# Two-layer hybrid attention and MoE block: second layer's modulation in the first layer's combining stage, latent attention in another order, layer 0 projections as three rounded products

## The chip, the cores and the metric

One core of a Trainium2 chip runs the whole program in one launch. The metric is the device time in microseconds (us), as the median of several executions. Differences are given against the kernel before. Five engines work side by side, each through its own list of instructions: TensorE (PE), VectorE (DVE), ScalarE (ACT), GpSimd (POOL) and SyncE (SP), which here only issues transfers. They wait for each other on semaphores.

## What is computed

A stream x of 1024 tokens and a context of 256 tokens, both 1024 wide, pass two layers (cut from the reference):

```python
mod   = silu(c)     @ ada_w[i] + ada_b[i]        # 6 x 1024 values for the stream
mod_c = silu(c_ctx) @ ada_w[i] + ada_b[i]        # and for the context
h, hc = modulate(x, sh_m, sc_m), modulate(xc, csh_m, csc_m)   # h = x * (1 + scale) + shift
# layer 0: 16-head window attention, 4 key/value heads, rotary, sink
q, k, v = split(h @ win_w_in, [1024, 1024 + 256])
# layer 1: latent attention, 16 heads
c_q, c_kv, k_rope = split(h @ mla_w_in, [512, 768])
q  = rms_norm(c_q)  @ w_uq      # heads of 64 + 32 rotated
kv = rms_norm(c_kv) @ w_ukv     # heads of 64 + 64
y  = softmax(q @ k.T * scale) @ v @ w_out        # 1280 keys for 1024 queries
x  = layer_norm(alpha * x + g_m * y)
y  = hier_moe(modulate(x, sh_f, sc_f))           # 32 experts, top 2 inside the top group
x  = layer_norm(alpha * x + g_f * y)             # layer 0 does the same for the context
```

All inputs are float32. `ada_w` has 1024 x 6144 values for each layer.

## The kernel before

The program is a row of stages. Each ends before the next begins, as its engines meet at the end of a block.

**Modulation** (`stage_mods`, L249 to L329) makes the 6144 values of both layers for stream and context. The weights come in 24 pieces of 2 MB (12 for each layer) through six buffers, issued by SP (L280). For each piece TensorE makes 8 products of 512 columns (L327); the stationary operand has two columns, silu(c) and silu(c_ctx), and the four outputs lie on four strips of the array. After four pieces VectorE adds the bias (L312), ACT issues the stores to the scratch tensor `mod` (L298).

**Transposed input** (`stage_transposed`, L333 on): ten tiles of 128 tokens. SP loads a tile (L361), TensorE transposes it (L378), and ACT (L392) and DVE (L409) each scale and shift half of it into `hT`, float32. Tiles are double buffered.

**Layer 0 projections** (`stage_window_qkv`, L420 on): ten chunks of 128 output columns of q and k. Each chunk is 8 contraction steps over 512, 512 and 256 tokens (L476), all float32, then two rotary products (L482). Afterwards come the values: ten token tiles, 8 steps of 256 columns each (L491). ACT copies results out, POOL multiplies by the cosine (L524), DVE by the sine and adds (L536, L542).

**Window attention, output projection, routing and experts** of layer 0 follow and are not touched.

**Combining** (`stage_combine`, L2169 on) runs for ten tiles in layer 0 and eight in layer 1. POOL gathers two expert rows for each token (L2213), ACT scales one (L2234), and DVE adds the other, gates, adds the residual (L2267, L2270, L2272) and takes the statistics (L2274 to L2278). ACT normalises (L2244), DVE and POOL apply gain and bias (L2259, L2225), SP loads x (L2197) and stores the result (L2200). All tiles are double buffered. TensorE does nothing here.

**Latent attention** (`stage_latent_attention`, L1081 on) has 16 steps, each for 2 heads and 512 queries. A step has 20 positions; at each one TensorE scores one chunk of 128 keys for one head (`chunk`, L1273 to L1275, three rounded products) and ACT takes the exponential (L1379). Woven between are the pieces of the next step: four parts of its query projection (`project_q`, L1233), eight `unit`s that score 128 queries against all keys to find the maximum (L1249, read by DVE's `maximum`, L1436), `rows` (L1260), and of this step the ten `mix` products with the values (L1282) and of the step before the `denominators` (L1294). The order is written out by hand in the tables `UNIT_AT`, `ROWS_AT`, `MIX_AT`, `TAIL_AT`. After every other step the keys of the next pair are projected (`project_k`, L1220). On DVE, `turn` rotates the projected query of head j (L1416 to L1418), `finish` is the reciprocal of the denominators and a product (L1442, L1447), `rest_q` and `rest_k` are the remainders of a rounded operand (L1424, L1430). DVE's order in a step is turn 0, finish, turn 1, rest_q 0, maximum, and so on. The first `unit` needs both heads turned.

## Time and profile before

| | us |
|---|---|
| median of 3 runs | 3921.26 |
| lowest, highest | 3915.81, 3925.36 |
| the profiled execution, its own time | 3916.49 |
| its span, first to last instruction | 3914.6 |

| engine | busy us | share |
|---|---|---|
| TensorE products | 3189.4 | 81% |
| TensorE weight loads | 1515.6 | 39% |
| VectorE | 1131.1 | 29% |
| ScalarE | 763.8 | 20% |
| GpSimd | 673.8 | 17% |

A float32 product leaves two records in the profile, a rounded (`fp32r`) one a single record. A record's length holds the drain of the array, so the time that a product takes is read from the distance between starts. A record's wait is written as idle time of its engine with the instruction that ended it.

### The profile page before, as it was taken

The numbers are of one execution on the slowest core, as the hardware profiler recorded it, in microseconds if no ns is written. First come the engines' busy times: TensorE is split into PE (matmuls) and PEld (weight loads), VectorE is DVE, ScalarE is ACT, GpSimd is POOL, SyncE is SP. The second block draws the span as 40 slices with busy tenths as digits, with TensorE's granted clock in tenths as the row PEclk, the third lists the DMA queues.
The fourth block names the chain that finished last, engine by engine and source line by source line (L and its number), as shares of the span: only waits on it lengthen the run. The fifth ranks groups of instructions, "written<-read, shape, count | busy, mean of one in ns | idle before, by whom it ended". The sixth has DMA issues, their size and how long they took to land. (4 is left out here: it accounts for less than half of the span.)

```text
span 3914.6 us, 37663 instructions
## 1 busy us (share of the span) xinstructions
PE 3189.4 (81%) x13602; PEld 1515.6 (39%) x13602; DVE 1131.1 (29%) x1745; ACT 763.8 (20%) x1332; POOL 673.8 (17%) x534
## 2 busy tenths in 40 slices
PE   3499799988838999996097888888897839999990
PEld 0255566654423333332053444444443413333330
DVE  0211244432350000002722444454442340000006
ACT  0100222221101111111223333333331101111112
POOL 0011000001110000001400344444452200000004
PEclk7699899989959999998598899999998959999995
DMA  9621232234219999984610000000004249999955
GB/s 385 252 70 55 56 104 97 79 125 158 86 38 393 365 391 386 357 335 156 216 35 18 9 11 11 11 11 11 10 6 155 91 179 387 385 380 391 371 196 191
DMA packets 180552, 681.38 MB, mean 174 GB/s; under 512 B 40944, under 2 KB 67824, under 8 KB 157648
## 3 DMA queue, kind: packets, MB, share of 16 engines
q1 hardware_dynamic: 149696, 607.60, 40.2%
q0 software_dynamic: 13104, 37.76, 2.7%
q10 hardware_dynamic: 17584, 33.77, 2.4%
q8 instruction: 106, 1.74, 0.2%
q14 instruction: 62, 0.51, 0.0%
HBM read 588.00 MB, written 106.27 MB: 177 GB/s over the span
## 5 line engine op out<-in xcount | busy, mean ns | idle before, releaser
L2013 PE MATMUL moe_ps_g<-moe_wgu,moe_xT 128*64 128x512 f32 x3456 | 790.7, 600 | 11.8 <-DMA moe_wgu<-in_moe_w_up 9.6
L2013 PEld LDWEIGHTS moe_ps_g<-moe_wgu,moe_xT 128*64 128x64 f32 x3456 | 240.5, 138 | 466.4 <-issue 463.4
L2036 PE MATMUL moe_ps_y<-moe_wd,moe_aT 128*64 128x512 f32 x1728 | 391.8, 595 | 1.0 <-DVE moe_aT L2147 1.0
L1190 POOL TENSOR_TENSOR mla_acc<-mla_acc,mla_probs 128x512 f32<-128x512 f32 x256 | 325.2, 1280 | 243.2 <-ACT mla_probs L1379 242.4
L1379 ACT ACTIVATE mla_probs<-mla_ps_b 128x512 f32<-128x512 f32 x320 | 189.8, 596 | 385.9 <-PE mla_ps_b L1275 376.7
L2147 DVE COPY moe_aT<-moe_ps_a 128x256 f32<-128x256 f32 x108 | 45.9, 425 | 754.5 <-PE moe_ps_a L2023 754.5
L1436 DVE TENSOR_REDUCE mla_top<-mla_ps_a 128x1 f32<-128x1280 f32 x128 | 190.9, 1491 | 180.2 <-PE mla_ps_a L1249 180.2
L1977 POOL DMA_INDIRECT moe_rows<-scratch_h,ff_tokens x55 | 54.7, 994 | 1081.8 <-PE moe_ps_x L2000 1057.2
L2036 PEld LDWEIGHTS moe_ps_y<-moe_wd,moe_aT 128*64 128x64 f32 x1728 | 119.4, 137 | 224.1 <-issue 216.4
L1249 PE MATMUL mla_ps_a<-mla_k_hi,mla_q_hi 96*128 96x512 f32 (+1 forms) x384 | 110.1, 398 | 96.9 <-DVE mla_q_raw L1418 54.8
L1282 PE MATMUL mla_ps_o<-mla_probs,mla_v_all 128*64 128x512 f32 x640 | 187.8, 669 | 0.0
L2097 ACT ACTIVATE moe_silu<-moe_ps_g 128x256 f32<-128x256 f32 x108 | 41.5, 384 | 747.7 <-PE moe_ps_g L2013 747.7
L476 PE MATMUL qkv_ps_ps<-layer_qkv_hT,qkv_w 128*128 128x512 f32 (+1 forms) x480 | 176.2, 527 | 13.5 <-DMA qkv_w<-in_win_w_in 13.5
L716 PE MATMUL wat_ps_b<-wat_q,wat_k 128*128 128x512 f32 x336 | 178.7, 625 | 5.3 <-DVE wat_q L823 5.2
L2141 DVE TENSOR_TENSOR moe_act_up<-moe_silu,moe_ps_g 128x256 f32<-128x256 f32 x108 | 45.5, 421 | 437.8 <-ACT moe_silu L2097 437.8
L1273 PE MATMUL mla_ps_b<-mla_q_hi,mla_k_hi 97*128 97x512 f32 x320 | 170.8, 534 | 0.0
L730 PE MATMUL wat_ps_o<-layer_v_all,wat_probs 128*128 x1344 | 168.3, 271 | 2.5 <-DVE wat_outs L836 2.3
L1613 PE MATMUL out_ps_y<-out_w,out_oT 128*128 128x512 f32 x320 | 153.2, 640 | 19.5 <-ACT out_oT L1646 9.4
L730 PEld LDWEIGHTS wat_ps_o<-layer_v_all,wat_probs 128*128 128x128 f32 x1344 | 164.0, 193 | 9.6 <-issue 8.7
L789 ACT ACTIVATE wat_probs<-wat_ps_b 128x512 f32<-128x512 f32 x168 | 100.4, 598 | 280.5 <-PE wat_ps_b L716 167.9
L816 DVE TENSOR_REDUCE wat_raw<-wat_ps_a 128x1 f32<-128x640 f32 (+2 forms) x160 | 111.4, 716 | 143.4 <-PE wat_ps_a L695 143.1
L1613 PE MATMUL out_ps_y<-out_w,out_o 128*128 128x512 f32 x256 | 118.3, 622 | 25.2 <-DMA out_w<-in_mla_w_out 23.7
(258 smaller groups left out, 3705.2 us busy)
## 6 DMA issues: line engine op xcount, KB each, us to landing
moe_wgu<-in_moe_w_gate SPq DMA_DIRECT2D x64, 2048.0 KB, 12.6
moe_wgu<-in_moe_w_up SPq DMA_DIRECT2D x64, 2048.0 KB, 17.5
moe_wd<-in_moe_w_down SPq DMA_DIRECT2D x64, 2048.0 KB, 13.3
mods_w<-in_ada_w SPq DMA_DIRECT2D x24, 2048.0 KB, 27.7
scratch_y<-moe_y ACTq DMA_DIRECT2D x216, 128.0 KB, 7.6
scratch_y<-wat_zeros SPq DMA_DIRECT2D x14, 1024.0 KB, 4.3
scratch_y<-wat_zeros SPq DMA_DIRECT2D x26, 512.0 KB, 2.7
out_x<-scratch_x SPq DMA_DIRECT2D x18, 512.0 KB, 4.7
```

Of the source, the lines that this page charges most:

```text
L476: last = nc.tensor.matmul(ps[n][:, 0:size], w[b][:, k, :], hT[:, k, at:at + size], start=(k == 0), stop=(k == KD - 1))
L716: last = nc.tensor.matmul(ps_b[n % 2][:, :], k[b][:, t * P:(t + 1) * P], q[b][:, :, blk * P:(blk + 1) * P], start=True, stop=mask is None)
L730: last = nc.tensor.matmul(ps_o[:, h * VW:(h + 1) * VW], probs[s % 2][:, c, h * P:(h + 1) * P], v_all[:, t, bass.ds(2 * i + b, 1), :].rearr ...
L816: nc.vector.tensor_reduce(raw[:, h:h + 1], ps_a[h % 2][:, at:BANK + CTX], AX, ALU.max).then_inc(max_ready, 1)
L1190: nc.gpsimd.tensor_tensor(sum_at[:, :], sum_at[:, :], probs[:, here, j, :], ALU.add).then_inc(added[j], 1)
L1273: nc.tensor.matmul(ps_b[j][:, :], kh[:, at], qh[:, :], start=True, stop=False)
L1282: last = nc.tensor.matmul(ps_o[s % 2][j * B_V:(j + 1) * B_V, :], v_all[:, c, 2 * (s // 2) + j, :], probs[:, (CH * s + c) % RING, j, :], st ...
L1379: nc.scalar.activation(probs[:, n % RING, j, :], ps_b[j][:, :], ACT.Exp, scale=B_SCALE).then_inc(exp_done, 1)
L1436: nc.vector.tensor_reduce(top[:, 4 * j + u:4 * j + u + 1], ps_a[:, 0:TALL], AX, ALU.max).then_inc(max_ready, 1)
L1613: last = nc.tensor.matmul(ps_y[:, n * BANK:(n + 1) * BANK], turned_o[:, k, :], w[:, k, n * BANK:(n + 1) * BANK], start=(k == 0), stop=(k = ...
L2013: last = nc.tensor.matmul(ps_g[n % 2][s * UNIT:(s + 1) * UNIT, :], xT[m % 2][:, k, at:at + UNIT], wgu[b][:, :, k, s * HALF:(s + 1) * HALF] ...
L2036: last = nc.tensor.matmul(ps_y[s * UNIT:(s + 1) * UNIT, (n % 2) * BANK:(n % 2 + 1) * BANK], aT[n % 2][:, j, s_a * UNIT:(s_a + 1) * UNIT], ...
```

## The change

It has four parts.

1. `stage_mods` makes layer 0 only: 12 pieces. The silu values go to a tile that lives through the program and has 32 columns, 30 of them zero. `stage_combine` of layer 0 makes layer 1's values: ACT issues five of the 12 pieces as its first instructions, SP the other seven, one in each turn t of its loop from 2 to 8, after the tile's store. TensorE makes the products, now over all 128 output partitions. DVE adds the bias in one instruction for each four pieces, before tiles 5 and 9 and at the end. SP also loads the bias rows (8 small transfers) at t = 1, behind a wait for a memset on POOL, and stores the sums at t = 7, 11 and the end.
2. `stage_transposed` writes the tile to a float32 buffer, ACT rounds it to `hT_hi`, DVE subtracts to get `hT_lo`. The constant tables are loaded before this stage and not after.
3. In `stage_window_qkv` each float32 product becomes three rounded ones, hi by hi, hi by lo, lo by hi. ACT rounds the weights and DVE makes their remainder, one chunk ahead.
4. Latent attention: DVE turns both heads ahead of `finish`; `project_q` moves from positions 1 to 4 to positions 0 to 3; units, mixes and rows move; the second `rows` goes to position 0 of the next step.

The diff, cut to its core:

```diff
+QUADS, MOD_COLS, MOD_KP, MOD_M = 3, 4 * BANK, 2, 32
+def mod_products(nc, n, ps, s_col, tile):
+    piece = n % MOD_PIECES
+    for kk in range(MOD_KP):
+        k = piece * MOD_KP + kk
+        for j in range(4):
+            last = nc.tensor.matmul(ps[32 * j:32 * j + MOD_M, :], s_col[:, :, k], tile[:, kk, j * BANK:(j + 1) * BANK],
+                                    start=(k == 0), stop=(k == KD - 1))
+    return last
...
@@ stage_transposed, act
-                        last = nc.scalar.activation(hT[:, k, bass.ds((i * 2 + b) * P, P)], ps[b][:, k * P:(k + 1) * P],
+                        last = nc.scalar.activation(h[b][:, k, :], ps[b][:, k * P:(k + 1) * P],
...
+                    act.wait_ge(ps_free_a[b], i + 2)
+                    act.wait_ge(ps_free_v[b], i + 2)
+                    nc.scalar.activation(hT_hi[:, :, bass.ds((i * 2 + b) * P, P)], h[b][:, :, :], ACT.Copy).then_inc(h_rounded[b], 1)
@@ stage_transposed, dve
+                    dve.wait_ge(h_rounded[b], i + 1)
+                    tile = bass.ds((i * 2 + b) * P, P)
+                    nc.vector.tensor_tensor(hT_lo[:, :, tile], h[b][:, :, :], hT_hi[:, :, tile], ALU.subtract).then_inc(h_split[b], 1)
@@ stage_window_qkv, pe
-                                last = nc.tensor.matmul(ps[n][:, 0:size], w[b][:, k, :], hT[:, k, at:at + size],
-                                                        start=(k == 0), stop=(k == KD - 1))
+                                nc.tensor.matmul(ps[n][:, 0:size], w_hi[b][:, k, :], hT_hi[:, k, at:at + size], start=(k == 0), stop=False)
+                                nc.tensor.matmul(ps[n][:, 0:size], w_hi[b][:, k, :], hT_lo[:, k, at:at + size], start=False, stop=False)
+                                last = nc.tensor.matmul(ps[n][:, 0:size], w_lo[b][:, k, :], hT_hi[:, k, at:at + size], start=False, stop=(k == KD - 1))
@@ stage_latent_attention
-    UNIT_AT = {6: (0, 0), 8: (0, 1), 9: (0, 2), 11: (0, 3), 12: (1, 0), 14: (1, 1), 15: (1, 2), 17: (1, 3)}
-    ROWS_AT = {13: 0, 19: 1}
-    MIX_AT = {6: 0, **{2 * c + 5: c for c in range(1, 8)}}
-    TAIL_AT = {0: 8, 1: 9}
+    UNIT_AT = {6: (0, 0), 9: (0, 1), 10: (0, 2), 11: (0, 3), 13: (1, 0), 14: (1, 1), 16: (1, 2), 18: (1, 3)}
+    ROWS_AT = 13
+    MIX_AT = {5: 0, 7: 1, 8: 2, 10: 3, 11: 4, 13: 5, 14: 6, 16: 7, 18: 8}
@@ stage_latent_attention, pe
                         chunk(s, i // 2, i % 2)
-                        if s and i in TAIL_AT:
-                            mix(s - 1, TAIL_AT[i])
+                        if s and i == 0:
+                            rows(s, 1)
+                        if nxt and i < 4:
+                            project_q(s + 1, i // 2, i % 2)
+                        if s and i == 0:
+                            mix(s - 1, CH - 1)
                         if s and i == DENOM_AT:
                             denominators(s - 1)
-                        if nxt and 1 <= i <= 4:
-                            project_q(s + 1, (i - 1) // 2, (i - 1) % 2)
+                        if i in MIX_AT:
+                            mix(s, MIX_AT[i])
                         if nxt and i in UNIT_AT:
                             unit(s + 1, *UNIT_AT[i])
-                        if i in MIX_AT:
-                            mix(s, MIX_AT[i])
@@ stage_latent_attention, dve
                         turn(z, 0)
+                        turn(z, 1)
                     if s:
                         finish(s - 1)
                     if nxt:
-                        turn(z, 1)
+                        maximum(z, 0, 0)
                         rest_q(z, 0)
-                        maximum(z, 0, 0)
-                        rest_q(z, 1)
                         maximum(z, 0, 1)
                         maximum(z, 0, 2)
+                        rest_q(z, 1)
@@ stage_combine, sync
+                    if ahead and t == 1:
+                        sp.wait_ge(mod_zeroed, 1)
...
+                    if ahead and 2 <= t < 2 + QUADS * MOD_PIECES - MOD_BUFS:
+                        n = MOD_BUFS + t - 2
+                        sp.wait_ge(mod_used, n - MOD_BUFS + 1)
+                        load_mod_piece(io, sp, 1, n, mod_w[n % MOD_BUFS]).then_inc(mod_in[n % MOD_BUFS], 16)
@@ stage_combine, act
+                if ahead:
+                    for n in range(MOD_BUFS):
+                        load_mod_piece(io, act, 1, n, mod_w[n]).then_inc(mod_in[n], 16)
```

## Rows read from the trace of the kernel before

**Rows 1.** Busy time by stretch; columns in the first line.

```profile
core 0: us, PE busy (x) PEld busy (x) DVE busy (x) ACT busy (x) POOL busy (x), PEclk, DMA share, GB/s
...
1820.00:1938.00 118.00, 3.65 (x16) 1.06 (x16) 82.81 (x101) 26.99 (x33) 55.84 (x30) 0.54 0.56 200
...
1840.00:1850.00 10.00, 0.00 (x0) 0.00 (x0) 6.00 (x8) 3.78 (x4) 3.67 (x3) 0.50 1.00 374
...
2230.00:2884.00 654.00, 578.85 (x2053) 284.83 (x2051) 324.67 (x250) 232.01 (x391) 301.77 (x259) 0.95 0.03 10
...
2384.00:2390.00 6.00, 5.44 (x15) 2.04 (x16) 3.18 (x4) 1.23 (x2) 0.46 (x1) 0.72 0.01 3
```

**Rows 2.** Timeline: the bias sums that end layer 0's and layer 1's modulation.

```profile
85.07 2.84 DVE L312 TENSOR_TENSOR mods_rows<-mods_ps_ps,mods_bias 2x512 f32<-2x512 f32 x4 [16.15 <-PE mods_ps_ps L327]
...
145.86 2.84 DVE L312 TENSOR_TENSOR mods_rows<-mods_ps_ps,mods_bias 2x512 f32<-2x512 f32 x4 [16.99 <-PE mods_ps_ps L327]
```

**Rows 3.** Timeline: VectorE's halves of the first and the tenth transposed tile.

```profile
159.98 1.37 DVE L409 TENSOR_SCALAR layer_qkv_hT<-tr_ps_ps,tr_scale,tr_shift 128x128 f32 x4 [4.45 <-PE tr_ps_ps L378]
...
185.25 1.36 DVE L409 TENSOR_SCALAR layer_qkv_hT<-tr_ps_ps,tr_scale,tr_shift 128x128 f32<-128x128 f32 x4 [1.74 <-PE tr_ps_ps L378]
```

**Rows 4.** Timeline of TensorE: float32 value products, then rounded products.

```profile
390.46 34.70 PE L491 MATMUL qkv_ps_ps<-qkv_wv,layer_qkv_hT 128*128 128x256 f32 x160
...
595.66 0.36 PE L695 MATMUL wat_ps_a<-wat_k_round,wat_q_round 128*128 128x256 f32 x1
595.86 0.34 PE L689 MATMUL wat_ps_a<-wat_k_round,wat_q_round 128*128 128x384 f32 x1
...
2307.63 0.39 PE L1273 MATMUL mla_ps_b<-mla_q_hi,mla_k_hi 97*128 97x512 f32 x1
2307.86 0.39 PE L1274 MATMUL mla_ps_b<-mla_q_lo,mla_k_hi 96*128 96x512 f32 x1
```

**Rows 5.** Groups by form: count, busy us, mean ns, idle before.

```profile
L1436 DVE TENSOR_REDUCE mla_top<-mla_ps_a 128x1 f32<-128x1280 f32 x128 | 190.9, 1491 | 180.2 <-PE mla_ps_a L1249 180.2
...
L1282 PE MATMUL mla_ps_o<-mla_probs,mla_v_all 128*64 128x512 f32 x640 | 187.8, 669 | 0.0
...
L1233 PE MATMUL mla_ps_a<-layer_cqT,mla_wq 128*128 128x512 f32 x256 | 123.1, 604 | 0.0
...
L1442 DVE RECIPROCAL mla_inv<-mla_ps_m 128x512 f32<-128x512 f32 x16 | 53.7, 3358 | 29.0 <-PE mla_ps_m L1294 28.6
...
L1416 DVE TENSOR_TENSOR mla_q_cos<-mla_ps_a,layer_rope_b 32x512 f32<-32x512 f32 x32 | 22.0, 688 | 258.0 <-PE mla_ps_a L1233 257.6
...
L1418 DVE TENSOR_TENSOR mla_q_raw<-mla_q_cos,mla_q_sin 32x512 f32<-32x512 f32 x32 | 41.8, 1307 | 1.1
...
L1350 ACT ACTIVATE mla_k_hi<-layer_kT 96x1280 fp32r<-96x1280 f32 x16 | 20.0, 1258 | 0.0
...
L542 DVE TENSOR_TENSOR qkv_out<-qkv_rawcos,qkv_rotsin 128x1024 f32<-128x1024 f32 x10 | 12.3, 1226 | 1.9 <-DVE qkv_rotsin L536 1.4
```

**Rows 6.** Timeline of layer 0's combining: POOL's last step of two tiles.

```profile
1865.57 3.32 POOL L2225 TENSOR_TENSOR mix_xo<-mix_xg,mix_ln_b 128x1024 f32<-128x1024 f32 x1 [2.39 <-DVE mix_xg L2259]
...
1874.43 3.32 POOL L2225 TENSOR_TENSOR mix_xo<-mix_xg,mix_ln_b 128x1024 f32<-128x1024 f32 x1 [2.39 <-DVE mix_xg L2259]
```

**Rows 7.** TensorE's waits, 2230 to 2884 us: total us, times, longest.

```profile
PE mla_ps_a L1249 <- DVE mla_q_raw L1418: 48.1, 13, 3.9
PE mla_ps_a L1249 <- DVE mla_top L1436: 26.1, 33, 0.9
```

**Rows 8.** Timeline: first unit in step 0, then in a later step.

```profile
2184.71 0.82 PE L1249 MATMUL mla_ps_a<-mla_k_hi,mla_q_hi 96*128 96x512 f32 x3 [0.92 <-DVE mla_q_raw L1418]
2185.46 1.08 PE L1282 MATMUL mla_ps_o<-mla_probs,mla_v_all 128*64 128x512 f32 x4
...
2384.56 0.91 PE L1249 MATMUL mla_ps_a<-mla_k_hi,mla_q_hi 96*128 96x512 f32 x3 [3.47 <-DVE mla_q_raw L1418]
2385.40 1.98 PE L1282 MATMUL mla_ps_o<-mla_probs,mla_v_all 128*64 128x512 f32 x4
```

More of the change, by code:

```diff
@@ L304, in _ @@
                 dve.wait_ge(bias_in, 128)
-                for u in range(2 * QUADS):
-                    l, quad = divmod(u, QUADS)
-                    dve.wait_ge(used, PIECES * (u + 1))
+                for u in range(QUADS):
+                    dve.wait_ge(used, MOD_PIECES * (u + 1))
                     if u >= 2:
@@ new lines, in turn @@
+                def turn(i, b):
+                    dve.wait_ge(out_ready[b], i + 1)
+                    for n in range(2):
+                        dve.wait_ge(rot_full[n], 2 * i + b + 3)
+                        nc.vector.tensor_tensor(rotsin[b][:, n * BANK:(n + 1) * BANK], ps_rot[n][:, :],
+                                                sin[:, n * BANK:(n + 1) * BANK], ALU.mult).then_inc(rotsin_ready[n], 1)
+                    for n in range(2):
+                        dve.wait_ge(rotsin_ready[n], 2 * i + b + 2)
+                    dve.wait_ge(cos_ready[b], i + 2)
+                    dve.wait_ge(stored[b], 16 * i + 16)
+                    nc.vector.tensor_tensor(out[b][:, 0:SEQ], rawcos[b][:, :], rotsin[b][:, :], ALU.add).then_inc(out_ready[b], 1)
@@ L546, in stage_window_attention @@
+                for b in range(2):
+                    rest_w(0, b)
+                with dve.Fori(0, PAIRS - 1) as i:
+                    for b in range(2):
+                        turn(i, b)
+                        rest_w(i + 1, b)
+                dve.wait_ge(wv_rounded, 1)
+                nc.vector.tensor_tensor(wv_lo[:, :, :], wv[:, :, :], wv_hi[:, :, :], ALU.subtract).then_inc(wv_split, 1)
+                for b in range(2):
+                    turn(PAIRS - 1, b)
 def stage_window_attention(nc, io, dr, const, v_all):
@@ L1474, in _ @@
                     if nxt:
-                        maximum(z, 0, 3)
-                        maximum(z, 1, 0)
                         maximum(z, 1, 1)
@@ L2165, in _, with stage_combine @@
                 spilled(dve, spill)
-def stage_combine(nc, io, dr, const, layer, tiles, weights, slots, out):
+def stage_combine(nc, io, dr, const, layer, tiles, weights, slots, out, s_col):
     with Stage(nc, f"mix{layer}") as st:
@@ L2186, in stage_combine @@
         ROWS_IN = 16 * (2 + kinds)
+        MOD_BUFS = 5
+        MOD_SUM_AT, MOD_STORE_AT = {5: 0, 9: 1}, {7: 0, 11: 1}
+        ahead = layer == 0
+        if ahead:
+            mod_w = [st.sb(f"mod_w{b}", [P, MOD_KP, MOD_COLS]) for b in range(MOD_BUFS)]
+            mod_bias = st.sb("mod_bias", [P, QUADS, BANK])
+            mod_rows = st.sb("mod_rows", [P, QUADS, BANK])
+            mod_ps = [st.ps(f"mod{b}", [P, BANK]) for b in range(QUADS)]
+            mod_in = st.sems("mod_in", MOD_BUFS)
+            mod_zeroed, mod_bias_in, mod_used, mod_summed, mod_stored = (
+                st.sem(n) for n in ("mod_zeroed", "mod_bias_in", "mod_used", "mod_summed", "mod_stored"))
         with nc.Block() as block:
@@ L2217, in _ @@
                     gather(t)
+                if ahead:
+                    nc.gpsimd.memset(mod_bias[:, :, :], 0.0).then_inc(mod_zeroed, 1)
                 pool.wait_ge(rows_in, ROWS_IN)
@@ L2263, in _ @@
                     s, b, n = t // NT_X, t % 2, 16 * (t // 2) + 16
+                    if ahead and t in MOD_SUM_AT:
+                        mod_sum(MOD_SUM_AT[t])
                     own = Chain(dve, summing, SUM * t)
@@ L2332, in feed_forward @@
                 stage_experts(nc, io, dr, const, layer, tiles, block_info, tokens)
-                stage_combine(nc, io, dr, const, layer, tiles, weights, slots, out)
+                stage_combine(nc, io, dr, const, layer, tiles, weights, slots, out, s_col)
         with Stage(nc, "layer0") as l0:
```

205 lines of the change are left out of this document (122 added, 83 removed).

## The prediction

> **What bounds the kernel now.** I read the page first: TensorE is busy for 3189 of the span's 3914.6 us, 81%, so a change pays where it takes TensorE's work or waits out, or shortens a stretch in which TensorE has nothing to do. Then the busy time by stretch [rows 1], which shows that the stages have different limits. The modulation stage is a stream of weights: its sums appear when the pieces have landed, at 85.07 us for layer 0 and 145.86 us for layer 1 [rows 2]. The transposed stage moves at 2.81 us a tile (nine tiles between 159.98 and 185.25) [rows 3]. The projections are bound by TensorE. In layer 0's combining VectorE is busy for 82.8 of the 118 us of its window, a tile takes 8.86 us, TensorE idles and the DMA engines are busy for 0.56 of the time [rows 1, 6]. In latent attention TensorE waits, above all for VectorE, and its granted clock is 0.95 [rows 1, 7].
>
> **Part 1a, half of the modulation leaves the front.** Twelve of 24 pieces go. Both layers' sums end the same way, so the gain is the distance of the two rows, 145.86 - 85.07 = **-60.8 us**, or 5.07 us a piece [rows 2]. The 32 instead of 2 stationary columns change the loads only; a piece's products have 5 us for themselves. This term I hold for firm within 2 us.
>
> **Part 1b, the same pieces in the combining stage.** What moves there: 12 loads of 2 MB (five issued by ACT ahead of its first scaling, seven by SP between a store and the next x load), 96 products on an idle TensorE, a memset on POOL, eight bias loads and twelve small stores on SP's queue, three additions on VectorE. The transfers decide. The window has 0.56 x 118 = 66 us of DMA work [rows 1], some 6 us of it for rows loaded once, so 6 us a tile. A tile that also carries a piece needs 6 + 5.07 = 11.1 us of DMA against the 8.86 us that it takes now [rows 6]: seven tiles times 2.2 gives 15.6 us. The five pieces at the front are 25 us of DMA work, while the stage's first gathers, gate rows and x tiles run: these already fill the DMA engines (1.00 from 1840 to 1850) [rows 1]. I take 12 us of delay for the first tile and 6 us more before the backlog is gone. Sum **+34 us**. Lower bound: all idle DMA time is used, 0.44 x 118 = 52 us, and 61 - 52 = 9 remain. Upper bound: nothing overlaps, 61. I take the middle because the front has no idle DMA time and the last two tiles no piece. SP's waits (for the memset, for used pieces, for the sums) stand ahead of the next x load and store; each x load has about a tile of slack, so they cost nothing as long as the pieces are consumed on time, and a tile each if not. VectorE's three additions are 2 us, inside the DMA time except the last, under 1 us.
>
> The Trainium skill's page "DMA: Bandwidth & Descriptors" (Rules for kernel authors) speaks against this part: spreading transfers over SP, ACT and GpSimd brings no bandwidth, as all run on the same 16 DMA engines. The 1.00 from 1840 to 1850 us is of that kind [rows 1]. By the rule taken strictly the whole 61 would be paid in any stretch that is already full, which is the rival C below.
>
> **Part 2, transposed tiles in two halves.** To a tile on VectorE are added a wait for ACT's rounding and a subtraction. ACT's rounding of 1280 columns is 1.258 us, so 1.0 for 1024; VectorE's operation over 1024 columns with two inputs is 1.23 us [rows 5]. VectorE's own half takes 1.37 [rows 3]. It can't start the next tile before the subtraction, and ACT can't round before VectorE's half: 1.37 + 1.0 + 1.23 and three handovers (my estimate, 0.1 each) give 3.9 us a tile instead of 2.81. TensorE, ACT's scaling and the x loads lie beside it. Ten tiles to the end of the last: 39 against 26.6, **+12 us**. Bounds: 5 (if the handovers vanish and the engines interleave better) and 20 (if the rounded output of VectorE is slow).
>
> **Part 3, three rounded products for one of float32.** A float32 product of 256 columns leaves two records: 34.70/160 = 0.217 us each, so 0.43, and 0.87 for 512 columns. Rounded products of 512 columns start 0.23 apart [rows 4]. For 256 columns no row has a run of them: half of 0.23 is 0.12, and the one at 595.66 holds the engine 0.20 before a product of another form [rows 4]. I take 0.13, since a run of equal forms is nearer to the first, and keep 0.20 as the bound. One contraction step of a chunk costs 2.17 now and 3 x (0.23 + 0.23 + 0.13) = 1.77 then; 80 of them gain 32. Values: 80 x (0.43 - 0.39) gains 3. Ahead of the first product come a rounding and a subtraction, +2.5. Later ones lie one chunk (over 14 us) ahead of their use, on ACT and VectorE, which are mostly idle here; cover gone, they would cost 2.3 a chunk. SP's load now waits for the remainder instead of the products of the chunk before, no later than it does now. Sum **-33 us**, with 0.20 for the narrow products +1.
>
> **Part 4, latent attention.** Thirteen steps fill the 654 us from 2230 to 2884, 50.3 each. In a step TensorE waits 3.7 us for the second turned head (48.1/13) and 2.0 for maxima (26.1/13) [rows 7]. The long wait has a second price: the mix that follows takes 1.98 instead of 1.08, and the granted clock of that stretch is 0.72; after the 0.92 us wait of step 0, where no `finish` stands between the turns, it does take 1.08 [rows 1, 8]. Over the window the clock's loss is 0.05 x 50.3 = 2.5 us a step. Without any of these a step takes 42.1.
> Now the new order. A chunk is 3 x 0.23 = 0.7, a mix about 1.0 to 1.2 (187.8/160), a projection part about 1.9 (123.1/64) [rows 5]. From the last projection part (position 3) to the first unit (6) stand three chunks and a mix, 3.1 us; the second turn takes two operations of 0.69 and one of 1.31 in the mean, 2.7 in all, which I let range from 2.2 to 3.3 [rows 5]. Wait 0 to 0.4: 0.2. But `finish` now stands ahead of the first maximum: 3.36 for the reciprocal, 0.7 for a product like the turn's, and the maximum's 1.49 make 5.6 us after the turn [rows 5], while TensorE has the unit, three chunks and two mixes, 4.7 to 4.9. Wait about 0.7 at the second unit. Units 2, 3 and 5 follow after 1.7 us of work, as long as a maximum takes with its handover: 0.1. The seventh and eighth mix come one chunk after their exponential: 0.4 together. In every other step `rest_k` stands among the later maxima: 1.6, so 0.8. The last unit is now at 18: `rows` waits 0.4 or, every other step, `project_k` waits 1.0; together 0.7 in the mean. Sum about 2.8, all waits of under 2 us, which I take to leave the clock up as the 0.92 did. A step takes 44.9 and gains 5.4; 14 steps (the thirteen and one at the end) gain 76: **-76 us**. Bounds: 35 (the clock's loss stays, and one more us of wait) to 95.
>
> **The sum** against the profiled execution's 3916.5: -60.8 + 34 + 12 - 33 - 76 = -124, so 3792.7. The median of the runs shown is 4.8 above it, which I add: **3797 us**.
>
> **Rivals.** Everything under 0.2% (8 us) counts as no change, about what a measurement of this kernel can tell.
> B, the stall in latent attention only moves: `finish` holds the first maximum longer than I reckon, the second unit waits 2 us or more, and the clock still falls. For it: the copies and roundings on ACT and POOL's additions also lengthen VectorE's turn (mean 1.31 against about 0.7 for its like) [rows 5]. Against it: step 0 [rows 8]. Price 14 x (2.5 + 0.5) = 42: 3839.
> C, the combining stage pays every piece: gathers, x and pieces queue on engines already at 1.00 at its start [rows 1], and SP's x loads stand behind the pieces. Price 61 - 34 = 27: 3824. Against it: 52 us of idle DMA time.
> D, the narrow rounded products are bound by their weight loads and take 0.20 [rows 4]: 34 us more, 3831.
> E, better than reckoned: combining at its lower bound, and the remaining waits half as long: 3752 to 3775, say 3764.
> F, slower than before: the rounded products are granted the low clock level. They are 80 x 3 x (1280 + 256) = 368,640 columns, 154 us at one column a cycle of 2.4 GHz and twice that at 1.2. Price +154: 3951. It decides from four fifths of the stage at the low level (124/154). Against it: the same kind of product in latent attention starts every 0.23 us at full clock [rows 4], for it only that no run of 1,000 of them is shown.
>
> **How the numbers follow.** Forecast 0.60, B 0.15, C 0.12, D 0.07, E 0.04, F 0.02. The forecast's own bounds, mostly the combining stage's 25 us either way and latent attention's 15, make it 3770 to 3825; B, C and D reach above, so the range is **3768 to 3842**. Faster 0.97, F gives 0.02 slower, and 0.01 is left for several of them at once ending within 0.2%.
>
> **What would show it.** The modulation stage ends near 85 us. VectorE's halves in the transposed stage start 3.9 us apart. Products of L476's successors start 0.23 and 0.13 apart at a granted clock of 1.00. In combining the DMA share is near 1 until the ninth tile and tiles are 10 to 12 us apart. In latent attention the waits for `q_raw` are under 0.5 us, those for `top` grow, a step is 45 us, and the granted clock is 0.99 or more. Most able to make the prediction wrong: the combining stage's start, and a wait in latent attention that I placed by hand.

## The result and the profile after

The changed kernel takes 3767.8 us in the median (3767.2 to 3768.7, 4 runs) against 3920.2 (3915.8 to 3925.4, 4 runs): a ratio of 0.961, interval 0.959 to 0.963, or 152 us less. The forecast was 3797; the result lies 0.2 us below the lower end of the range. The profiled execution took 3768.7 us with a span of 3766.6.

The page of the changed kernel, busy time (share of the span) by engine:

```profile
span 3766.6 us, 38345 instructions
...
PE 3135.4 (83%) x13922; PEld 1535.2 (41%) x13922; DVE 1166.9 (31%) x1757; ACT 784.4 (21%) x1353; POOL 694.2 (18%) x536
```

TensorE was busy for 3189 us before and is for 3135 now, so only 54 of the 148 us that the span lost are busy time. The other 94 were idle time.

Busy time by stretch, the columns as in [rows 1]. The stretches are latent attention, layer 0's combining, and the projections without the value products:

```profile
2177.00:2764.00 587.00, 577.49 (x2150) 286.68 (x2149) 354.80 (x261) 239.26 (x403) 339.18 (x273) 1.00 0.04 12
1740.00:1880.00 140.00, 43.35 (x192) 7.30 (x192) 84.37 (x103) 26.66 (x31) 55.59 (x31) 0.56 0.88 347
152.00:307.00 155.00, 154.74 (x754) 126.63 (x755) 36.12 (x38) 25.83 (x39) 23.11 (x10) 0.99 0.22 70
```

Against [rows 1] the granted clock of latent attention rose from 0.95 to 1.00, and TensorE is idle there for 9.5 of 587 us, where it was for 75 of 654. In combining the DMA engines' share rose from 0.56 to 0.88.

TensorE's waits in latent attention from 2177 to 2764 us, to be read beside [rows 7]:

```profile
PE mla_ps_a L1276 <- DVE mla_top L1495: 5.9, 6, 1.0
PE mla_ps_m L1316 <- DVE mla_top L1495: 1.4, 7, 0.2
```

No unit of scores (L1305) has a recorded wait any more, neither for the turned head nor for a maximum. What is left in the records is the key projection (L1276), once in two steps, and the rows (L1316). Two short waits of the units leave no record; the section on why the prediction missed finds them.

Timeline of VectorE: the last bias sums of the modulation stage (they answer to [rows 2]), then two tiles of the transposed stage ([rows 3]):

```profile
84.75 2.84 DVE L329 TENSOR_TENSOR mods_rows<-mods_ps_ps,mods_bias 2x512 f32<-2x512 f32 x4 [15.62 <-PE mods_ps_ps L266]
...
104.67 1.37 DVE L426 TENSOR_SCALAR tr_h<-tr_ps_ps,tr_scale,tr_shift 128x128 f32<-128x128 f32 x4 [4.13 <-PE tr_ps_ps L389]
107.54 1.23 DVE L431 TENSOR_TENSOR layer_qkv_hT_lo<-tr_h,layer_qkv_hT_hi 128x1024 f32 x1 [1.50 <-ACT layer_qkv_hT_hi L409]
...
112.61 1.36 DVE L426 TENSOR_SCALAR tr_h<-tr_ps_ps,tr_scale,tr_shift 128x128 f32<-128x128 f32 x4
...
116.52 1.36 DVE L426 TENSOR_SCALAR tr_h<-tr_ps_ps,tr_scale,tr_shift 128x128 f32<-128x128 f32 x4
```

The sums came at 145.86 and come at 84.75 us, 61.1 earlier. Tiles stand 3.91 us apart (112.61 to 116.52), where they stood 2.81 apart.

Timeline of TensorE in the projections, rounded products of 512 and of 256 columns ([rows 4]):

```profile
164.15 0.39 PE L500 MATMUL qkv_ps_ps<-layer_qkv_hT_hi,qkv_w_hi 128*128 128x512 f32 x1
164.38 0.39 PE L501 MATMUL qkv_ps_ps<-layer_qkv_hT_lo,qkv_w_hi 128*128 128x512 f32 x1
...
165.30 0.28 PE L501 MATMUL qkv_ps_ps<-layer_qkv_hT_lo,qkv_w_hi 128*128 128x256 f32 x1
165.42 0.28 PE L502 MATMUL qkv_ps_ps<-layer_qkv_hT_hi,qkv_w_lo 128*128 128x256 f32 x1
```

Wide ones start 0.23 us apart, narrow ones 0.12. The durations 0.39 and 0.28 overlap and are no price; the distance of two starts is.

Timeline of POOL in layer 0's combining, its last step of three tiles ([rows 6]):

```profile
1794.95 3.34 POOL L2318 TENSOR_TENSOR mix_xo<-mix_xg,mix_ln_b 128x1024 f32<-128x1024 f32 x1 [5.10 <-DVE mix_xg L2364]
...
1808.01 3.32 POOL L2318 TENSOR_TENSOR mix_xo<-mix_xg,mix_ln_b 128x1024 f32<-128x1024 f32 x1 [6.57 <-DVE mix_xg L2364]
...
1818.00 2.34 POOL L2318 TENSOR_TENSOR mix_xo<-mix_xg,mix_ln_b 128x1024 f32<-128x1024 f32 x1 [3.51 <-DVE mix_xg L2364]
```

The steps between them are 13.1 and 10.0 us, against 8.9 in [rows 6].

In the rest of this text combining is read between two events: the first gather that POOL issues, and the start of its last addition (L2225 before, L2318 after). In latent attention a step is the distance of two reciprocals on VectorE (L1442 before, L1501 after), as a mean of twelve.

### The profile page after: what moved, and what is told of

It reads as the page before. It is cut to its first block and busy times, and to the rows that moved or that the text cites. A ratio compares the mean times of both kernels' runs of the same rounds, so it can differ in the third digit from the quotient of the medians.

```text
span 3766.6 us, 38345 instructions
## 1 busy us (share of the span) xinstructions
PE 3135.4 (83%) x13922; PEld 1535.2 (41%) x13922; DVE 1166.9 (31%) x1757; ACT 784.4 (21%) x1353; POOL 694.2 (18%) x536
## 5 line engine op out<-in xcount | busy, mean ns | idle before, releaser
L1246 POOL TENSOR_TENSOR mla_acc<-mla_acc,mla_probs 128x512 f32<-128x512 f32 x256 | 344.9, 1362 | 116.8 <-ACT mla_probs L1436 116.4
L1338 PE MATMUL mla_ps_o<-mla_probs,mla_v_all 128*64 128x512 f32 x640 | 172.6, 618 | 0.7 <-ACT mla_probs L1436 0.7
L1329 PE MATMUL mla_ps_b<-mla_q_hi,mla_k_hi 97*128 97x512 f32 x320 | 151.7, 474 | 0.0
L2162 ACT ACTIVATE moe_y<-moe_ps_y 128x512 f32<-128x512 f32 x108 | 64.5, 597 | 306.8 <-PE moe_ps_y L2095 306.8
L1330 PE MATMUL mla_ps_b<-mla_q_lo,mla_k_hi 96*128 96x512 f32 x320 | 127.3, 398 | 0.0
```

Of the source, the lines that this page charges most:

```text
L1246: nc.gpsimd.tensor_tensor(sum_at[:, :], sum_at[:, :], probs[:, here, j, :], ALU.add).then_inc(added[j], 1)
L1329: nc.tensor.matmul(ps_b[j][:, :], kh[:, at], qh[:, :], start=True, stop=False)
L1330: nc.tensor.matmul(ps_b[j][:, :], kh[0:B_QD, at], ql[0:B_QD, :], start=False, stop=False)
L1338: last = nc.tensor.matmul(ps_o[s % 2][j * B_V:(j + 1) * B_V, :], v_all[:, c, 2 * (s // 2) + j, :], probs[:, (CH * s + c) % RING, j, :], st ...
```

## The experiments

Three groups: each part of the change alone, which says what term of the sum was wrong; the reasons of latent attention; the reasons of combining. Times are medians. All ratios are against the kernel before (3918 to 3922 us in these comparisons). Each has an uncertainty of 0.16% to 0.2%, 6 to 8 us, so two changed kernels that differ by less can't be told apart by their times alone.

### Each part alone

**part_mla**: the kernel before with the new position tables of TensorE, the new positions on ACT and the new order on VectorE.

> The kernel before with the reordered latent attention alone (the position tables of TensorE, the positions of ACT's copies and roundings, the order on VectorE). The profile of the full change has latent attention some 96 us shorter, where the prediction had 76. Theory M, the term itself was mis-sized (no new waits to speak of, and the clock's dips gone): -96, so about 3824. Rival, the prediction's 76 was right for the reordering and the other 20 us came from a neighbouring part of the change: 3844.

3823.1 us, ratio 0.975 (0.974 to 0.977): 98.6 us less. The term itself was mis-sized. A step is 43.4 us, as in the full change, and was 50.3.

**part_mod**: the modulation's halves moved, the rest as before.

> The kernel before with the moved modulation alone (half of the weight pieces leave the first stage and are loaded, multiplied and added in layer 0's combining). By the difference of the two traces -61 at the front and +31 in combining: -30, about 3890. The prediction had -61 + 34 = -27: 3893. Rival, the parts are not additive and part of the front's gain came only with the constants' load that the third part moves: 3895 or more.

3892.0 us, ratio 0.992 (0.991 to 0.994): 29.7 us less.

**part_rounded**: the split tiles and the three rounded products.

> The kernel before with the split transposed tiles and the three rounded products alone. The prediction had +12 - 33 = -21: 3899. Theory from the trace of the full change (512 columns 0.227 us apart, 256 columns 0.12 apart, tiles 3.9 us apart, first products after a fill of some us): -25 to -27, about 3894. Rival, narrow products cost as much as wide ones: 3930.

3893.9 us, ratio 0.994 (0.992 to 0.995): 27.8 us less.

The three add up to 156 us, the full change brings 152. The parts are additive within the uncertainty of the ratios.

### Latent attention

**order_on_vector_only**: the old positions on TensorE and ACT, and only this on VectorE:

```diff
                     if nxt:
                         turn(z, 0)
+                        turn(z, 1)
                     if s:
                         finish(s - 1)
                     if nxt:
-                        turn(z, 1)
-                        rest_q(z, 0)
                         maximum(z, 0, 0)
+                        rest_q(z, 0)
...
```

> The kernel before, in which only VectorE's order in latent attention is the new one (both turns ahead of finish and the maxima); TensorE's and ACT's positions are the old ones. Theory S, the order on VectorE is the whole gain: 3.7 us of wait and 2.5 us of clock a step vanish, at most 0.7 us comes back: -77 or more, 3843 or less. Theory P, the positions matter as much: in the old table the second unit stands at 8, 3.4 us of work after the first, where 5.6 are needed for finish and the first maximum, so some 2.2 us of wait come back a step; -21 if the clock still dips (3899), -56 if it doesn't (3864).

3872.9 us, ratio 0.988 (0.986 to 0.990): 48.8 us less, half of the part. TensorE's waits from 2230 to 2848 us:

```profile
PE mla_ps_a L1249 <- DVE mla_top L1436: 39.3, 48, 1.3
PE mla_ps_a L1249 <- DVE mla_q_raw L1418: 11.8, 13, 0.9
```

The wait for the turned head shrank from 3.7 to 0.9 us a step, that for maxima grew from 2.0 to 3.0. The granted clock is 0.99 in this stretch, so of theory P it is the case without a dip, and that was 9 us too low (3864). It holds in kind: `finish` ahead of the first maximum does make TensorE wait, with the old positions. But the waits sum up to 3.9 us a step, spread over several units, where P had one of 2.2.

**finish_between_turns**: the changed kernel with `finish` between the two turns, all positions new.

```diff
                     if nxt:
                         turn(z, 0)
-                        turn(z, 1)
                     if s:
                         finish(s - 1)
                     if nxt:
+                        turn(z, 1)
                         maximum(z, 0, 0)
```

> The changed kernel, in which VectorE's finish stands between the two turns again; all positions stay. The first unit then waits for a turn that ends 4.05 us later (3.36 + 0.69), with next to no slack. Theory W, idle time and clock together as the prediction had it: 3.9 us of wait a step, the granted clock falls behind it and busy time rises by 1.6 to 2.5 us a step, 0.2 comes back at the second unit: 5.3 to 6.2 x 14 = +74 to +87, 3842 to 3855. Rival, the wait has no second price: +52, 3820, and a granted clock of 1.00.

3785.8 us, ratio 0.966 (0.964 to 0.968): 18 us more than the changed kernel, where both theories had 52 or more. Its waits from 2180 to 2770 us, and the busy row of the same stretch:

```profile
PE mla_ps_a L1305 <- DVE mla_q_raw L1477: 18.4, 14, 1.3
```

```profile
2180.00:2770.00 590.00, 565.65 (x2115) 282.65 (x2113) 358.31 (x255) 234.20 (x395) 329.40 (x266) 1.00 0.04 12
```

The recorded wait is 1.3 us a step, not 3.9. The changed kernel's own timeline of VectorE says why I was wrong: after the first turn the engine idles for 2.87 us until the second head is projected, and most of `finish` fits in there.

```profile
2211.25 1.74 DVE L1477 TENSOR_TENSOR mla_q_raw<-mla_q_cos,mla_q_sin 32x512 f32<-32x512 f32 x1
2215.86 0.69 DVE L1475 TENSOR_TENSOR mla_q_cos<-mla_ps_a,layer_rope_b 32x512 f32<-32x512 f32 x1 [2.87 <-PE mla_ps_a L1289]
```

So with the new positions the place of `finish` is worth 18 us; with the old ones the whole new order on VectorE is worth 49. All of this part but the place of `finish` is worth 99 - 18 = 81, worked out from part_mla and this run; the old order as a whole was not run with the new positions. The two halves of the edit cover the same wait, and their single effects must not be added. And behind waits of 1.3 us the granted clock stayed at 1.00.

**fill_the_wait**: the kernel before, where the chunk at position 6 is computed six times over.

```diff
-                    nc.tensor.matmul(ps_b[j][:, :], kh[:, at], qh[:, :], start=True, stop=False)
...
+                    for n in range(times):
+                        nc.tensor.matmul(ps_b[j][:, :], kh[:, at], qh[:, :], start=True, stop=False)
...
-                        chunk(s, i // 2, i % 2)
+                        chunk(s, i // 2, i % 2, 6 if s and nxt and i == 6 else 1)
```

> The kernel before, in which TensorE repeats the three products of the chunk at position 6 five more times (5 x 0.7 = 3.5 us, same inputs, same result, only the last one signals), right ahead of the first unit, where it waited 3.7 us for the second turn. The wait turns into work of the same length. Theory K, the idle time makes the clock fall and that costs 1.6 us (the busy time's difference of the two traces) to 2.5 us a step: -22 to -35, 3886 to 3898, granted clock 0.98 or more. Rival, the slow mixes behind the wait have another cause, such as VectorE's accesses: no change, 3920.

3890.4 us, ratio 0.993 (0.991 to 0.994): 31 us less, with 3.5 us of useless work in each step. Thirteen steps of it, busy row and waits:

```profile
2232.11:2853.45 621.34, 595.16 (x2244) 312.64 (x2243) 318.87 (x248) 230.30 (x388) 302.14 (x258) 1.00 0.04 11
```

```profile
PE mla_ps_a L1249 <- DVE mla_top L1438: 26.2, 33, 0.9
```

The clock is 1.00 where it was 0.95 [rows 1], and the maxima's waits are what they were [rows 7]. Only the idle time ahead of the first unit has become work, so that idle time had made the clock fall. Thirteen steps took 651.98 us before (reciprocals at 2228.04 and 2880.02) and take 621.34 now, 2.4 less a step. Of these 0.2 are the rest of a wait of 3.7 that 3.5 of work filled, which leaves 2.2 us a step for the clock; the prediction had 2.5. The run also gives the step without recorded waits: 621.34/13 = 47.8, less 3.5 of repeats and 2.0 of waits, is 42.3. The prediction had 42.1.

**old_unit_positions**: the changed kernel with the units where they stood.

```diff
-    UNIT_AT = {6: (0, 0), 9: (0, 1), 10: (0, 2), 11: (0, 3), 13: (1, 0), 14: (1, 1), 16: (1, 2), 18: (1, 3)}
+    UNIT_AT = {6: (0, 0), 8: (0, 1), 9: (0, 2), 11: (0, 3), 12: (1, 0), 14: (1, 1), 15: (1, 2), 17: (1, 3)}
```

> The changed kernel with the old positions of the units alone (6, 8, 9, 11, 12, 14, 15, 17 in place of 6, 9, 10, 11, 13, 14, 16, 18). Theory A, the room between the units decides: in the changed kernel the second unit starts 5.42 us after the first and finish plus the first maximum take 5.45, so it just fits; at 8 there are 1.0 us less, at 9 and 12 a unit follows after one chunk, where a maximum with its handover takes 1.8: 0.8 to 1.0 each. Some 2.3 us a step, -0.5 where the wait of the key projection goes: +25, 3793. Rival, the maxima's waits follow from VectorE's order and not from the positions: within 5 us of the changed kernel, 3768 to 3773.

3831.1 us, ratio 0.977 (0.976 to 0.979): 63 us more than the changed kernel. The positions decide, and by more than twice what I reckoned. Its waits from 2180 to 2790 us and the first three units of a step in its timeline:

```profile
PE mla_ps_a L1305 <- DVE mla_top L1495: 52.1, 59, 1.0
```

```profile
2226.15 0.81 PE L1305 MATMUL mla_ps_a<-mla_k_hi,mla_q_hi 96*128 96x512 f32 x3
...
2231.57 0.85 PE L1305 MATMUL mla_ps_a<-mla_k_hi,mla_q_hi 96*128 96x512 f32 x3 [0.97 <-DVE mla_top L1495]
...
2234.00 1.26 PE L1305 MATMUL mla_ps_a<-mla_k_hi,mla_q_hi 96*128 96x512 f32 x3 [0.89 <-DVE mla_top L1495]
```

A unit with a chunk behind it takes 1.4 us, but the next unit can't start before 2.43 us have gone (2231.57 to 2234.00): its own products, the signal, the maximum's 1.49, the signal back. With a chunk and a mix between, it is 2.5 and fits. The new table has a mix in every short distance; the old one lacks it in three places (the units at 9, 12 and 15), now that mixes stand ahead of the units. These wait 0.9 to 1.0 us each. The fourth wait is that of the second unit, now at 8, for `finish` and the first maximum (0.97 us, 2226.15 to 2231.57). That gives 4 us of waits a step (52.1 in 13), and the step is 47.8. The second unit starts 5.42 us after the first, exactly as in the changed kernel, where it stands a chunk later and has no recorded wait: with the new positions too VectorE still sets this distance.

**last_mix_later**: one number of the changed kernel.

```diff
-    MIX_AT = {5: 0, 7: 1, 8: 2, 10: 3, 11: 4, 13: 5, 14: 6, 16: 7, 18: 8}
+    MIX_AT = {5: 0, 7: 1, 8: 2, 10: 3, 11: 4, 13: 5, 14: 6, 16: 7, 19: 8}
```

> The changed kernel with one number changed: the mix of position 18 in latent attention goes to 19, behind the last unit. In the trace of the changed kernel the only waits of TensorE left are that of the key projection for the last maximum (1.15 us in 7 steps) and of the rows (0.36 us, 14 steps). With the mix between, 1.7 us of work stand between the last unit and the key projection. Theory: -8 to -11, 3757 to 3760. Rival, the wait moves to the exponentials' ring or the next unit: 3768 and no change.

3765.8 us, ratio 0.962 (0.960 to 0.964), against 0.961 of the changed kernel: no change. Its waits from 2178 to 2765 us:

```profile
PE mla_ps_a L1305 <- DVE mla_top L1495: 7.2, 14, 0.9
```

The 7.3 us of waits of the changed kernel became 7.2 at another place. With the mix gone from between them, the units at 16 and 18 stand 2.1 us apart, under the 2.43, so the last unit waits: 0.18 us in a step without key remainders (at 2238.14), 0.84 in one where VectorE also makes them (at 2284.01). The rival's number was right: the wait only moved, here to the last unit.

### Combining

**pieces_spread**: ACT issues the first five pieces one by one behind its scalings.

```diff
-                if ahead:
-                    for n in range(MOD_BUFS):
-                        load_mod_piece(io, act, 1, n, mod_w[n]).then_inc(mod_in[n], 16)
...
                     if t + 1 < tiles:
                         weigh(t + 1)
+                    if ahead and t < MOD_BUFS:
+                        load_mod_piece(io, act, 1, t, mod_w[t]).then_inc(mod_in[t], 16)
```

> The changed kernel, in which ACT issues the five first pieces of combining one by one behind its scalings of tiles 1 to 5, not all five ahead of the first. Theory D, the stage is bound by the sum of its transfers (DMA engines at about 1.00 for 100 us): the first tile starts 9 us earlier, the last ends within 3 us of where it did, 3765 to 3771. Rival, the delay of the first tile is paid in full beside the slower tiles: -9, 3759.

3776.7 us, ratio 0.963 (0.962 to 0.965): 9 us more, outside both. But 6.4 of them have arisen before the first gather (1752.06 for 1745.70), in stages that the edit doesn't touch. **half_the_bytes**: each of the twelve pieces loads 1 MB, and TensorE uses that half for both of its products, so half of the second layer's modulation weights is left out.

```diff
-    return eng.dma_start(tile[:, :, :], src[:, piece * MOD_KP:(piece + 1) * MOD_KP, quad * MOD_COLS:(quad + 1) * MOD_COLS])
+    kp = MOD_KP if layer == 0 else 1
+    return eng.dma_start(tile[:, 0:kp, :], src[:, piece * MOD_KP:piece * MOD_KP + kp, quad * MOD_COLS:(quad + 1) * MOD_COLS])
...
-            last = nc.tensor.matmul(ps[32 * j:32 * j + MOD_M, :], s_col[:, :, k], tile[:, kk, j * BANK:(j + 1) * BANK],
+            last = nc.tensor.matmul(ps[32 * j:32 * j + MOD_M, :], s_col[:, :, k], tile[:, 0 if half else kk, j * BANK:(j + 1) * BANK],
```

> The changed kernel, in which each of the twelve pieces in combining is loaded only by half (1 MB; TensorE uses that half for both of its products, so half of the second layer's modulation weights is left out). Waits, signals and instructions are the same. Theory D, the sum of the transfers sets combining: 12 x 2.5 = 30 us of DMA work less. The stage had grown by 31; it falls back to within 5 us of its old length: 3738 to 3745. Rival, the pieces cost by their waits, their place on SP's queue and the front, not by bytes: a third of that or less, 3758 or more.

3750.5 us, ratio 0.957 (0.955 to 0.959): 17 us less, between theory D (23 to 30) and its rival (10 or less). The two together, worked out from the timelines of POOL, in us:

```
                   first gather to      first to last      sum
                   first addition       addition
before                  25.3                74.4           99.7
changed kernel          37.7                91.9          129.5
pieces_spread           25.5               106.8          132.2
half_the_bytes          37.6                77.0          114.6
```

From its first gather to its last addition pieces_spread takes 2.7 us longer than the changed kernel, within the 3 us that theory D gave it. Half the bytes make the stage 14.9 us shorter, half of what D had.

The stage has two prices. The tiles' distances follow the bytes: 17.5 us with all of them, 2.6 with half. The delay of the first tile does not: 12.4 us with 10 MB ahead and 12.3 with 5 MB. The first addition of the three kernels on VectorE (changed, half the bytes, spread) shows what it waits for:

```profile
1767.78 1.28 DVE L2380 SCALAR_TENSOR_TENSOR mix_both<-mix_y,ff_weights,mix_mixed 128x1024 f32<-128x1024 f32 x1 [33.59 <-DMA mix_ln_b<-in_ln_ffn_b]
```

```profile
1774.73 1.28 DVE L2381 SCALAR_TENSOR_TENSOR mix_both<-mix_y,ff_weights,mix_mixed 128x1024 f32<-128x1024 f32 x1 [33.55 <-DMA mix_ln_b<-in_ln_ffn_b]
```

```profile
1764.49 1.29 DVE L2378 SCALAR_TENSOR_TENSOR mix_both<-mix_y,ff_weights,mix_mixed 128x1024 f32<-128x1024 f32 x1 [23.94 <-DMA mix_y<-scratch_y,ff_slots]
```

With pieces ahead, the broadcast rows that SP loads (`ln_b` last) come late, by the same time for 5 and for 10 MB. A reading that fits is that the queues share the engines while both have work, so what counts is that pieces are still pending when the rows land, not how many. The queues' bytes bear it out: up to 1770 us, when the first addition has started, the pieces' queue has moved 5.10 MB in the changed kernel, and up to 1777 us 5.04 MB with half the bytes, so 5 MB are just enough to last until then. It stays argued, as nothing under 5 MB was tried. Spread, the first tile isn't late at all, but the same bytes are paid later, between the tiles. The DMA engines don't idle at its start either: they are busy for 0.88 of the first 5 us from 1752 and for 0.98 or more of each of the next eleven. They dip later, to 0.75 to 0.82 in four such stretches, where those of the changed kernel stay at 0.86 or more until 1865. The DMA share over the 130 us of combining in the changed kernel, the 120 with half the bytes, and the 132 with the pieces spread:

```profile
1745.00:1875.00 130.00, 43.35 (x192) 7.30 (x192) 83.62 (x102) 26.66 (x31) 53.26 (x30) 0.55 0.92 364
```

```profile
1752.00:1872.00 120.00, 41.03 (x192) 7.18 (x192) 84.45 (x103) 26.77 (x31) 55.77 (x31) 0.57 0.79 298
```

```profile
1752.00:1884.00 132.00, 37.45 (x192) 7.25 (x192) 83.53 (x102) 26.44 (x31) 53.30 (x30) 0.60 0.91 358
```

0.92 x 130 is 120 us of transfers, and 0.91 x 132 the same 120: with all the bytes their sum is nearly the whole stage, wherever the first five stand. With half of them it is 0.79 x 120 = 95, and the transfers no longer fill the stage.

**a_third_in_transposed**: four of the twelve pieces go to the transposed stage; ACT issues them at its start, TensorE multiplies them between tiles.

```diff
...
-                halves(pe, turn)
+                for t in range(NT_ALL):
+                    turn(t // 2, t % 2, t // NT_X)
+                    if t in (4, 6, 8, 9):
+                        n = (4, 6, 8, 9).index(t)
+                        pe.wait_ge(mod_in[n], 16)
+                        mod_products(nc, n, mod_ps, s_col, mod_w[n]).then_inc(mod_used, 1)
...
+                for n in range(MOD_PIECES):
+                    load_mod_piece(io, act, 1, n, mod_w[n]).then_inc(mod_in[n], 16)
                 for b in range(2):
                     act.sem_inc(ps_free_a[b], 1)
...
```

> The changed kernel, in which four of the twelve pieces (the first third of layer 1's modulation) are loaded, multiplied and added in the transposed stage, whose DMA engines are busy for 0.38 and whose TensorE mostly idles; eight stay in combining. Theory D: combining gives back 31/12 = 2.6 us a piece, so -10, and the transposed stage hides its 20 us of transfers in 30 us of idle DMA time, at most +3 for the last products and the addition: 3757 to 3762. Rival, the pieces stand in the way of the x tiles there and the stage grows by 8 to 20 us: 3766 to 3778.

3777.6 us, ratio 0.964 (0.962 to 0.965): 10 us more. **a_third_behind_plus_last_mix**: the same, but ACT issues a piece ahead of its tiles 0, 2, 4 and 5.

> The kernel of the run with a third of the pieces in the transposed stage, in which ACT issues them behind the small loads, one ahead of its tiles 0, 2, 4 and 5, plus the mix at 19. There the transfers ahead of the small loads had delayed the stage's start by 12 us, and the stage grew by 17 in all while combining gave back 8. Theory D: combining -8, transposed +3 to +6, so 2 to 5 us below the kernel with the mix at 19 alone, 3753 to 3757. Rival, the pieces still stand in the way of the x tiles: +5 or more against it.

3768.6 us, ratio 0.962 (0.961 to 0.964), against 3765.8 and 0.962 of last_mix_later: no change by the times, between theory D and its rival (5 or more). The stages say more. From the first gather to the last addition combining takes 123.7 and 125.5 us, 6 and 4 less than the 129.5; the first product of the projections comes 17 and 11 us later than without the third. In the second kernel TensorE's waits from 102 to 150 us are:

```profile
PE tr_ps_ps L408 <- DMA tr_x<-scratch_x: 38.0, 5, 18.1
```

The pieces stand in the way of the x tiles, as both rivals said, and what combining gives back is less than 2.6 us a piece, since five pieces still stand ahead of its first tile. No version here that computes the whole beats the changed kernel by more than the runs can tell.

## Why the prediction missed

**Part 1a, the front: right.** 61.1 us for 60.8.

**Part 1b, combining: right in size and near in split, half right in its reason.** 129.5 - 99.7 = 29.8 us for a forecast of 34, of which 12.4 for the first tile (12) and 17.5 for the distances (22). The distances were reckoned as bytes over idle DMA time, and that half_the_bytes bears out. The first tile's 12 had the right size by some luck: I counted 25 us of DMA work, but half of it delays the tile as much. Rival C, in which every piece is paid in full, would have cost 61; about half of the pieces' time fell on engines that were idle before, so C was wrong. The Trainium skill's page "DMA: Bandwidth & Descriptors" (Rules for kernel authors) has the transfers of SP, ACT and GpSimd all run on the same 16 DMA engines. The trace agrees: all three issue in the 130 us of combining, and the share is 0.92. Part 1 alone brought 29.7 for a forecast of 27.

**Part 2, the split tiles: right.** 3.91 us a tile for 3.9.

**Part 3, the rounded products: right in kind, too small.** Narrow products start 0.12 us apart, half of a wide one, not 0.13, and rival D with 0.20 is out. The value products went from 34.7 us to 29.1 (their first start at 308.58, their last at 337.66), 5.6 for my 3. From the first product to the last the projections take 185.4 us (152.26 to 337.66) for 226.5 before (198.70 to 425.16), 41 less where I had 35. Parts 2 and 3 together brought 27.8 where the sum had 21. F is out too, since the granted clock was 0.99.

**Part 4, latent attention: here the prediction failed.** It had 76 us, with 95 as the far bound; part_mla measured 98.6, so the term lies outside its own bounds. The mechanism was right, that the order removes the long wait and with it the clock's loss. The step that failed is "Sum about 2.8", the size of the waits that the new order would bring. They are 1.1 us a step, the 43.4 of the step less the 42.3 without waits, and 7.3/13 = 0.6 of them have a record. What I had summed came out so:

```
                                  forecast, us a step     measured
first unit, second turn                  0.2              0.24, no record
second unit, behind finish               0.7              0.25, no record
other units                              0.1              0
mixes 7 and 8                            0.4              0.1 at most, no record
rest_k among the maxima                  0.8              0
rows or key projection                   0.7              0.6
```

The other two numbers held: the step without waits is 42.3 (42.1), the clock 2.2 (2.5). 50.3 - 43.4 = 6.9 us a step, against 5.4, and 14 x 1.5 is 21 of the 22.6 us that the term was short. Parts 2 and 3 brought 6.8 more than forecast and part 1 2.7, the whole 4 less than its parts: that makes the 29 us between forecast and result. One sign that I had named came out the other way: the waits for `top` did not grow, their records shrank from 26.1 us to 7.3.

The waits without a record show in the distances of starts. A product's record is 0.40 us long, but the next one can start 0.23 after it, so a wait of under 0.17 us hides in the record's end, and of a slightly longer one no idle time is written either. In the kernel before, a unit that waits for nothing starts 0.23 us after a chunk's last product:

```profile
2390.34 0.40 PE L1275 MATMUL mla_ps_b<-mla_q_hi,mla_k_lo 96*128 96x512 f32 x1
2390.57 0.73 PE L1249 MATMUL mla_ps_a<-mla_k_hi,mla_q_hi 96*128 96x512 f32 x3
```

In the changed kernel the first two units of a step, the only ones that follow a chunk, start 0.46 to 0.49 us after it, in every step. Here they are, and below them VectorE's second turn, `finish` and the first maximum:

```profile
2218.74 0.40 PE L1331 MATMUL mla_ps_b<-mla_q_hi,mla_k_lo 96*128 96x512 f32 x1
2219.21 0.82 PE L1305 MATMUL mla_ps_a<-mla_k_hi,mla_q_hi 96*128 96x512 f32 x3
...
2224.15 0.40 PE L1331 MATMUL mla_ps_b<-mla_q_hi,mla_k_lo 96*128 96x512 f32 x1
2224.63 0.85 PE L1305 MATMUL mla_ps_a<-mla_k_hi,mla_q_hi 96*128 96x512 f32 x3
```

```profile
2217.30 1.76 DVE L1477 TENSOR_TENSOR mla_q_raw<-mla_q_cos,mla_q_sin 32x512 f32<-32x512 f32 x1
2219.09 3.36 DVE L1501 RECIPROCAL mla_inv<-mla_ps_m 128x512 f32<-128x512 f32 x1
2222.49 0.69 DVE L1506 TENSOR_TENSOR mla_outs<-mla_ps_o,mla_inv 128x512 f32<-128x512 f32 x1
2223.09 1.48 DVE L1495 TENSOR_REDUCE mla_top<-mla_ps_a 128x1 f32<-128x1280 f32 x1
```

The first unit starts 0.15 us after the turn has ended (2219.06), the second 0.06 after the maximum (2224.57). These are the same distances as in order_on_vector_only, where both waits are recorded (units at 2320.35 and 2325.77). So VectorE releases both units here too. I gave it 5.6 us for `finish` and the maximum and it took 5.5 (2219.09 to 2224.57). I gave TensorE 4.7 to 4.9 us of work for the same stretch, and it had 5.2, from 2219.21 to 2224.38, where the unit could have started: three chunks, two mixes and a unit, and a change of form costs 0.1 us beyond the distance in a run of equal products (0.34 instead of 0.23 behind a mix). The wait is the difference of the two sums, so errors of 0.4 and 0.1 us took most of it away. The step as a whole didn't show them, since its 42.1 had been measured, not added up.

That waits of this kind exist was right: order_on_vector_only has 3.9 us of them in its records and old_unit_positions 4.0. My sizes erred in both directions, too large for the table that has room, and too small (2.3) for the one that lacks it. Rival B, whose stall only moves, is out by the same rows. Rival E was nearest in its number, 3764, and had half of its reason: the waits were less than half, but combining lay near the middle, not at its lower bound. The range was too narrow below because latent attention went into it with 15 us either way, so a table of positions in which the units hardly wait was not among its cases.

## What to carry to other kernels

A ping-pong between two engines has one number, the shortest time from one start to the next (here 2.43 us between units), and an order by hand is judged by comparing each distance in the table with it; read it from two rows with a wait between them, not from durations. Where no wait is recorded, compare the distance of two starts with the same pair elsewhere: a short wait shows only there. Where a wait is the difference of two sums of many small terms, forecast a wide range for it (from zero to twice its size would have been enough here), and let the range of the whole carry it. A filler of the same length in the place of a long wait tells at once what the clock costs beside the wait.

## What was not expected of the hardware

After idle time of 3.5 to 3.9 us once a step TensorE's granted clock fell (0.95 over the stretch), which cost 2.2 us a step more; after waits of 1.3 us once a step it stayed at 1.00 (finish_between_turns), and with over four waits of 0.9 to 1.0 us a step it was 0.98 (old_unit_positions).

VectorE's addition of the second turned head (32 x 512) takes 0.68 us in order_on_vector_only (L1418 at 2319.52) and 1.76 in the changed kernel (L1477 at 2217.30); in the slow case GpSimd's addition had begun just before it (2217.24), in the fast one it began behind it (2319.74). That they share something is a reading of these two places that no run has tested.

Five pieces of 1 MB on another queue delay a stage's first tile as much as five of 2 MB.
